# Turning the second norm's activations with DMA instead of TensorE

### Which function is being tuned?

```python
    x = x + jnp.concatenate([conv_out, ssm_out], axis=-1) @ w_out
    hn = rms_norm(x, norm_ffn)
    x = x + (jax.nn.silu(hn @ w_gate) * (hn @ w_up)) @ w_down
```

### What was edited?

The eight transposes of each tile of the second norm become eight DMAs that transpose 128 x 128 blocks straight from XN into XT. SP issues them in order in its loop over the tiles, between the stores and the loads. TensorE no longer has `tr(1, t)`, and ScalarE and VectorE no longer copy these tiles from PSUM. The first norm is as it was.

```diff
+        XTD = [sig("xtd%d" % i) for i in range(4)]
...
                 if f == 0:
-                    xt_ready(1, q)
+                    for t in range(max(0, need_t(q) - 4), need_t(q)):
+                        e.wait_ge(*XTD[t % 4](t))
...
             for t in range(NTILE):
                 w_out(t)
-                if t >= 3:
-                    tr(1, t - 3)
-            tr(1, 14)
-            gate_up(0, 0)
-            tr(1, 15)
-            gate_up(0, 1)
-            tr(1, 16)
-            for q in range(2, 5):
+            for q in range(5):
                 gate_up(0, q)
...
                 if t >= 4:
-                    e.wait_ge(*TR((1, t - 4, 1)))
+                    e.wait_ge(*XTD[t % 4](t - 4))
                 sq(1, t, X2[t % 8][:, :], XN[t % 4][:, :])
                 rt(1, t, 1)
-                if t >= 3:
-                    xts(1, t - 3)
...
+            def turn_xn(t):
+                e.wait_ge(*XNV((1, t)))
+                for k in range(8):
+                    e.dma_start_transpose(out=XT[:, k, t * 128:(t + 1) * 128],
+                                          in_=XN[t % 4][:, k * 128:(k + 1) * 128]).then_inc(
+                        XTD[t % 4].sem, XTD[t % 4].up(t, 16))
...
                     load_x2(t + 6)
-            e.wait_ge(*TR((1, 15, 1)))
+                if t >= 1:
+                    turn_xn(t - 1)
+            turn_xn(16)
+            e.wait_ge(*XTD[3](15))
```

More of the change, by code:

```diff
@@ L733, in silu @@
                     SLA.sem, SLA.up((f, q)))
-            xts(1, 14)
             for q in range(5):
                 silu(0, q)
-                if q < 2:
-                    xts(1, 15 + q)
             for f in range(1, NF):
@@ L1068, in vector @@
                     xn1(t - 1)
-                if t >= 3:
-                    xt(1, t - 3)
             xn1(16)
-            xt(1, 14)
             for q in range(5):
                 act(0, q)
-                if q < 2:
-                    xt(1, 15 + q)
             for f in range(1, NF):
@@ L1195, in gpsimd @@
             e.wait_ge(*STO(0))
-            e.wait_ge(*TR((1, 14, 1)))
             e.wait_ge(*XNV((1, 16)))
```

### What did one profiled run look like?

One profiled execution on the slowest core, in us unless ns is written; L12 is line 12 of the kernel. 1 busy time (PEld: TensorE's weight loads), 2 busy tenths in 40 slices (PEclk: granted clock), 3 DMA queues, 4 the chain that ended last, 5 costly groups with the idle time before them and its releaser, 6 DMA issues.

```text
span 810.8 us, 13091 instructions; the slowest of 8 cores (806.9 to 810.8 us)
## 1 busy us (share of the span) xinstructions
PE 756.8 (93%) x4876; PEld 394.5 (49%) x4876; DVE 370.5 (46%) x542; ACT 256.2 (32%) x488; POOL 63.0 (8%) x97
## 2 busy tenths in 40 slices
PE   1678798999799999999999999999999999999996
PEld 1345554555354555555555555555555444444442
DVE  4779669999955888212222222211222122323332
ACT  6686652544246445111111111111111121111111
POOL 3004060001100001010010100100100000000000
PEclk9998999999899999999999999999999999999999
DMA  8921112024435885423242242332420323322221
GB/s 215 324 59 22 32 14 41 15 40 65 94 75 212 272 255 161 84 51 68 39 70 49 40 78 40 52 66 40 72 46 1 101 104 108 104 104 104 103 97 60
DMA packets 24397, 72.51 MB, mean 89 GB/s; under 512 B 2832, under 2 KB 3856, under 8 KB 24336
## 3 DMA queue, kind: packets, MB, share of 16 engines
q0 software_dynamic: 10368, 24.12, 17.9%
q1 hardware_dynamic: 13680, 47.34, 17.3%
q10 hardware_dynamic: 288, 0.21, 0.1%
HBM read 77.60 MB, written 18.17 MB: 118 GB/s over the span
## 4 chain that ended last, share of the span: by engine, by line
PE 87%; DVE 4%; issue 3%; ACT 2%; DMA 2%; SPq 0%; DVEq 0%; ACTq 0%
PE PSUM L420 40%; PE PSUM L434 20%; PE PSUM L289 13%; PE PSUM L405 7%; DMA XR<-x 2%; PE PSUM L376 2%; PE PSUM L394 2%; PE PSUM L269 1%; PE PSUM L381 1%; DVE S L880 1%; PE PSUM L311 1%; ACT XT L503 1%; ACT JNK L486 1%; DVE XN L793 0%; ACT KT L676 0%
## 5 line engine op out<-in xcount | busy, mean ns | idle before, releaser
L420 PE MATMUL PSUM<-XT,WGU 128*128 128x436 bf16 (+1 forms) x1760 | 324.0, 347 | 0.0
L420 PEld LDWEIGHTS PSUM<-XT,WGU 128*128 128x128 bf16 x1760 | 171.9, 98 | 151.0
L928 DVE TENSOR_TENSOR ACT<-PSUM,SIL 128x436 bf16<-128x436 f32 (+1 forms) x110 | 67.2, 611 | 252.8 <-PE PSUM L420 252.3
L434 PE MATMUL PSUM<-WD,ACT 128*128 128x512 bf16 x748 | 161.6, 379 | 1.0 <-DVE ACT L928 1.0
L732 ACT ACTIVATE SIL<-PSUM 128x436 f32<-128x436 f32 (+1 forms) x110 | 58.7, 534 | 258.9 <-PE PSUM L420 258.8
L289 PE MATMUL PSUM<-XT,WIN 128*128 128x436 bf16 (+1 forms) x640 | 128.4, 362 | 7.0 <-DVE XT L807 2.7
L434 PEld LDWEIGHTS PSUM<-WD,ACT 128*128 128x128 bf16 x748 | 73.1, 98 | 89.5 <-issue 1.4
L289 PEld LDWEIGHTS PSUM<-XT,WIN 128*128 128x128 bf16 x640 | 63.7, 101 | 68.3 <-issue 19.9
L1088 DVE TENSOR_TENSOR X1R<-PSUM,X1R 128x512 f32<-128x512 f32 x34 | 23.5, 692 | 84.5 <-PE PSUM L434 84.5
L486 ACT ACTIVATE JNK<-X1R 128x1024 bf16<-128x1024 f32 x17 | 18.0, 1058 | 138.4 <-DVE X1R L1088 138.4
L405 PE MATMUL PSUM<-WOUT,MIX 128*128 128x512 bf16 x272 | 61.0, 379 | 0.0
(11 more groups left out here) (131 smaller groups left out, 519.3 us busy)
## 6 DMA issues: line engine op xcount, KB each, us to landing
WGU<-wgu POOLq DMA_DIRECT2D x22, 512.0 KB, 5.1
XR<-x SPq DMA_DIRECT2D x17, 512.0 KB, 16.6
X<-x SPq DMA_DIRECT2D x17, 512.0 KB, 6.6
x_s<-X SPq DMA_DIRECT2D x17, 512.0 KB, 4.2
X1R<-x_s SPq DMA_DIRECT2D x17, 512.0 KB, 3.9
y<-YO SPq DMA_DIRECT2D x17, 512.0 KB, 2.9
WD<-wd POOLq DMA_DIRECT2D x22, 256.0 KB, 6.0
WIN<-win POOLq DMA_DIRECT2D x16, 256.0 KB, 5.4
```

Source lines behind the costliest of these rows:

```text
L420: mm = e.matmul(PSUM[:, b, 0:hi - lo], lhsT=WGU[f % 3][:, gi, k, :], rhs=XT[:, k, lo:hi], start=(k == 0), stop=(k == 7))
L434: mm = e.matmul(PSUM[:, b, :], lhsT=ACT_[f][:, t * 128:(t + 1) * 128], rhs=WD[f][:, half * 512:(half + 1) * 512], start=(f == 0), stop=(f ...
L928: e.tensor_tensor(out=ACT_[f][:, lo:hi], in0=PSUM[:, b, 0:hi - lo], in1=SIL[(5 * f + q) % 2][:, 0:hi - lo], op=MUL).then_inc(ACV.sem, ACV. ...
```

### How fast was the old version?

| what | before |
|---|---|
| time, median of 3 runs | 812.81 us |
| the profiled execution, its own time | 812.36 us |
| span of its slowest core | 810.8 us |
| TensorE matmuls busy | 756.8 us (93%) |
| VectorE, ScalarE, GpSimd busy | 370.5, 256.2, 63.0 us |
| matmuls of both norms' transposes (L269) | 272, busy 22.0 us |
| chain that ended last, on TensorE | 87% |

### What happened to the run time?

The kernel now needs 15.6% more time.

The kernel became slower: 940.72 us median of 4 runs against 812.65 us beside it, ratio 1.1563 with a 95% interval of 1.1545 to 1.1581, so 128 us were lost. The ratio is of the runs in the fast state alone; one run of each kernel, 1033.0 and 952.9 us, was in a slower one. The profiled execution has a span of 939.3 us on its slowest core, against 810.8 us.

What follows compares the result with a forecast made beforehand. It took TensorE to bound the stretch before and SP's queue after: ending at 260 + 17(0.65 + 8c) + 3 + 3, c = 0.9, the chunk ends near 399 us, and 67 us lost make 880 us, range 805 to 955.

Steps and rivals of the forecast that it cites:

- two bounds: For one transposing issue on SP: plain issue 0.32 us, giving 805 us; whole way to landing 2.5 us, giving nearly 1,100.
- TensorE bounds the stretch: Around the change, TensorE's output projection (3.45 us), transposes (0.45 us each) and gate-and-up products (2.95 us per chunk) set the time.
- at most 17 x 0.45 = 7.6 us could leave it: All 17 transposes leave TensorE's path in the changed stretch, 0.45 us each, at most 7.6 us saved.
- the copies from PSUM: PSUM copies on ScalarE and VectorE that go with the transposes were claimed to be off the path; no saving counted.
- SP would be the limit: SP's in-order queue of 136 transposing DMAs needs 7.85 us per tile; the fifth gate-and-up chunk ends near 399 us.
- SP's delay would reach the projection through late loads of X: SP's queue also loads X for later tiles; its delay makes the projection wait too, no separate size given.
- the price c of one transposing issue: SP's time for one transposing DMA issue, priced by no row; estimated at 0.9 us, eight per tile.
- The second term: SP's other issues in each tile, storing x_s and loading X: 0.65 us added to 8c per tile.
- The floor: Lowest price of one transposing issue on SP: that of a plain issue, 0.32 us, which fits and gives 805 us.
- the chance of 0.3 for 805: Other side: transposing DMAs issue like plain ones, SP keeps up, TensorE takes back 7.6 us; 805 us, chance 0.3.

### Why was the prediction right, and which terms were too small?

The direction and the mechanism were right, and 940.7 us lies within 805 to 955; the point, 880 us, was too low. That the range held is in part its width: no row priced a transposing issue, the prediction guessed between two bounds, and by its own sum the upper end, 955 us, stands for an issue of about 1.45 us. The main cause of the 128 us lost: SyncE (SP) issues 136 transposing DMAs in order, each holds its queue for 1.23 us and 0.05 us of gap, and the first round of gate-and-up products cannot get its last activations before that queue is through, so the fifth of that round's five chunks of positions started at 454.9 instead of 329.2 us. With one transposing call per tile in place of eight, same bytes and same turning, the kernel took 808.3 us, 0.6% less than before the change; with four of the eight calls left out it took 855.8, 85 us less for 87 us of SP.

- That TensorE bounds the stretch, and that at most 17 x 0.45 = 7.6 us could leave it: right. With one transposing call per tile 4.8 us of it were kept, the other 2.8 went into two waits of these products for turned blocks.
- That the copies from PSUM, which went too, are off the path: the traces agree. Before the change the chain holds nothing but TensorE from 255 to 400 us, and nothing of what ScalarE and VectorE saved shows in the time after it, while SP sets the pace.
- That SP would be the limit and the fifth chunk the place where it shows: right. From 261.9 to 452.2 us the chain of waits after the change holds nothing but SP's queue, then the last landing of 2.4 us, then the fifth chunk.
- That SP's delay would reach the projection through late loads of X: the projection did wait, 31.5 us, but by another way. VectorE waited for no load of X; ScalarE waited 124.5 us for transposes that still read the buffers of normalised tiles, and VectorE and TensorE behind it. It costs nothing of its own, since SP sets the pace.
- The term that was most too small is the price c of one transposing issue. The prediction took the geometric middle of 0.32 and 2.5 us, 0.9; the trace has 1.23, 1.28 with the gap. Over 136 issues the difference of 0.38 is 52 us, most of the 61 us between 880 and 940.7. Nothing but the two bounds spoke for 0.9; that it came out within a third of the measured price is luck.
- The second term, 0.65 us for SP's other work per tile, was too small as well. Two issues of 0.32 and 0.33 were counted; with the store's issue at 0.52 us and the waits and gaps between, it was about 1.2 us for a tile with a load and 0.7 without, 15 us in all where 11 were counted. SP's start at 261.9 instead of 260 us and the 2.8 us that TensorE lost at its lower granted clock, which the prediction did not count, make most of the rest.
- The floor was wrong. "Its floor is the plain 0.32, which fits: 805 us" assumed that eight plain issues in a row take 0.32 us each. With eight plain DMAs of the same blocks, which turn nothing, an issue took 0.59 us and the kernel 856.0. So even at the price of plain DMAs the change would have lost 43 us, and the chance of 0.3 for 805 stood on a price that this queue does not give for blocks issued one right behind the other.

The Trainium skill, page "Advanced Engine Details and Errata", section "X-Bar Transpose (TRN2)", says that transposing DMAs are as fast as regular ones. The runs differ from it for these blocks: issue by issue it was 1.23 against 0.59 us, and the kernel 940.7 against 856.0. For the time from issue to landing of one block they agree with it, with 2.4 us median in both.

The Trainium skill, page "DMA: Bandwidth & Descriptors", section "Rules for kernel authors", says to join small transfers, since under 64 KB one pays mostly overhead. The runs agree: a block here is 32 KB, and eight blocks in one call held SP for 1.28 to 1.50 us in the first six tiles, against 1.23 us for one.

### What carries over to other kernels?

A DMA that replaces work on a busy engine is paid for in issue time on the queue that carries it, as here. So count the instructions per tile, multiply by the price of one, and compare with the time in which the busy engine works a tile (here 3.45 us against 8 x 1.28). In these runs the price went by the instruction before it went by the bytes (40 us of SP for 17 calls, 176 for 136, the same blocks), so shape the transfer to be one instruction per tile first. And take the price of an issue from a stretch where issues follow each other without a gap; the price of a lone one is a floor (0.32 against 0.59 us here).

### What did the runs show of the hardware that was not expected?

- A transposing DMA of eight 128 x 128 blocks held the issuing queue for 1.28 to 1.50 us in the first six tiles, one of a single block for 1.23 us. Later in the same stretch the call of eight blocks held it for up to 7.66 us, with the DMA engines full; whether that is the reason was not tested.
- How long a plain issue held SP's queue went with the gap before it. In a row with gaps of 0.05 us it took 0.59 us in the median; the store of x_s took 0.52 us with a gap of 0.1 us before it, and 0.32 or 0.33 with one of 0.42 us or more, as before the change. Why was not tried.
- Four transposing issues (half of a tile's blocks) and eight plain ones (all of them) held the queue equally long, 5.11 and 5.16 us. With eight DMAs of one block per tile, a block landed after 2.4 us in the median, turned or not.
